# Three 130-column matmuls in place of two of 260 in the weight-stationary stages of a decoder trunk

## What was changed

Every product of the weight-stationary stages becomes three matmuls of 130 columns (128 in the own-token stages) into one PSUM sum: high x high, high weights x low activations, low weights x high activations (`PASSES`, the order of L297 and L554). Low x low is no longer computed. The `LOW` and `QL` copies, the sums of the two halves and the second residual add are gone. VectorE multiplies PSUM by `RSB` directly (two banks in one operation), and GpSimd takes over the low part of the inner activations of the first feed-forward. PSUM banks are released by that VectorE operation.

```diff
         def product(p, bank, col, tok, fresh=None, rows=range(KT)):
-            n = 2 * width(tok)
+            n = width(tok)
...
-                for w in range(2):
+                for w, a in PASSES:
                     c = k * 256 + col
-                    i = mm(PS[:, bank, 0:n], WR[:, p % RING, w, c:c + P], H[:, :, k, tok],
+                    i = mm(PS[:, bank, 0:n], WR[:, p % RING, w, c:c + P], H[:, a, k, tok],
...
         def down_part(sums, m, first, end, operand, n, ready):
-                for w in range(2):
-                    i = mm(PS[:, sums.banks[m % 3], 0:2 * n], WR[:, p % RING, w, c:c + P], operand(k),
+                for w, a in PASSES:
+                    i = mm(PS[:, sums.banks[m % 3], 0:n], WR[:, p % RING, w, c:c + P], operand(k, a),
...
 # scalar_program
-        def low(p, e, n):
-            act.wait_ge(w_used, p + 1)
-            if e >= 2:
-                act.wait_ge(e_sum, e - 1)
-            op(LOW[:, e % 2, :, 0:n], PS[:, 2 * (e % 2):2 * (e % 2) + 2, n:2 * n]).then_inc(e_low, 1)
...
 # vector_program
-        def q_sums(i):
-            dve.wait_ge(q_low, i + 1)
-            tt(QS[:, i, :, :], QL[:, i % 2, :, :], PS[:, q_banks(i), 0:FULL], ALU.add).then_inc(q_sum, 1)
+        def q_scaled(i):
+            dve.wait_ge(w_used, TQ + i + 1)
+            tt(QS[:, i, :, :], PS[:, q_banks(i), 0:FULL], RSB[:, T_FULL].unsqueeze(1).broadcast_to([P, 2, FULL]),
+               ALU.mult).then_inc(q_rs, 1)
...
-                    tt(X[:, m, tok], X[:, m, tok], PS[:, sums.banks[m % 3], 0:n], ALU.add).then_inc(x_half, 1)
-                for m in sums.tiles_of(i):
-                    dve.wait_ge(x_half, KT * sums.stage + m + 1)
-                    tt(X[:, m, tok], X[:, m, tok], PS[:, sums.banks[m % 3], n:2 * n], ALU.add).then_inc(x_add, 1)
+                    tt(X[:, m, tok], X[:, m, tok], PS[:, sums.banks[m % 3], 0:n], ALU.add).then_inc(x_add, 1)
...
-        def sums_of(e, n):
-            dve.wait_ge(e_low, e + 1)
-            tt(SUM[:, e % 2, :, 0:n], LOW[:, e % 2, :, 0:n], PS[:, 2 * (e % 2):2 * (e % 2) + 2, 0:n], ALU.add).then_inc(e_sum, 1)
+        def scaled(p, e, norm=None):
+            if norm:
+                dve.wait_ge(n_rs, norm + 1)
+            dve.wait_ge(w_used, p + 1)
+            tt(SUM[:, e % 2, :, :], PS[:, 2 * (e % 2):2 * (e % 2) + 2, 0:FULL],
+               RSB[:, T_FULL].unsqueeze(1).broadcast_to([P, 2, FULL]), ALU.mult).then_inc(e_rs, 1)
...
-            if j:
-                inner_lo(j - 1)
-        inner_lo(FF_TILES - 1)
...
 # gpsimd_program
-        def scaled(e, tok, norm=None):
-            n = width(tok)
-            if norm:
-                pool.wait_ge(n_rs, norm + 1)
-            pool.wait_ge(e_sum, e + 1)
-            tt(SUM[:, e % 2, :, 0:n], SUM[:, e % 2, :, 0:n], RSB[:, tok].unsqueeze(1).broadcast_to([P, 2, n]), ALU.mult).then_inc(e_rs, 1)
+        def inner_lo(j):
+            pool.wait_ge(act_hi, j + 1)
+            tt(A[:, j, 1, :], A32[:, j % 2, :], A[:, j, 0, :].bitcast(F32), ALU.subtract).then_inc(act_lo, 1)
...
         for j in range(FF_TILES):
-            scaled(j, T_FULL, 1 if j == 0 else None)
+            inner_lo(j)
```

More of the change, by code:

```diff
@@ L174, in decoder_kernel @@
     VTOK = sb("VTOK", [4, HKV * HD], F32)
-    QL, QS, QSQ = sb("QL", [2, 2, FULL], F32), sb("QS", [4, 2, FULL], F32), sb("QSQ", [2, 2, FULL], F32)
+    QS, QSQ = sb("QS", [4, 2, FULL], F32), sb("QSQ", [2, 2, FULL], F32)
     QN, Q1, Q2 = (sb(n, [2, FULL], F32) for n in "QN Q1 Q2".split())
@@ L180, in decoder_kernel @@
     A = sb("A", [FF_TILES, 2, FULL], F32R)
-    LOW, SUM = sb("LOW", [2, 2, FULL], F32), sb("SUM", [2, 2, FULL], F32)
+    SUM = sb("SUM", [2, 2, FULL], F32)
     A32, SG = sb("A32", [2, FULL], F32), sb("SG", [2, FULL], F32)
@@ L201, in decoder_kernel @@
         sem("k_" + s) for s in "ev sq ss mean pow bc n rot 1 2 r".split())
-    q_low, q_sum, q_rs, q_sq, q_ss, q_mean, q_pow, q_bc, q_n, q_rot, q_1, q_2, q_r = (
-        sem("q_" + s) for s in "low sum rs sq ss mean pow bc n rot 1 2 r".split())
+    q_rs, q_sq, q_ss, q_mean, q_pow, q_bc, q_n, q_rot, q_1, q_2, q_r = (
+        sem("q_" + s) for s in "rs sq ss mean pow bc n rot 1 2 r".split())
     v_ev, v_tr, v_tok = sem("v_ev"), sem("v_tr"), sem("v_tok")
@@ L207, in decoder_kernel @@
     o_hi, o_lo, x_add = sem("o_hi"), sem("o_lo"), sem("x_add")
-    e_low, e_sum, e_rs = sem("e_low"), sem("e_sum"), sem("e_rs")
+    e_rs = sem("e_rs")
     silu_done, mul_done, act_hi, act_lo = sem("silu_done"), sem("mul_done"), sem("act_hi"), sem("act_lo")
-    z_done, y_step, y_rs, d_done, x_half = sem("z_done"), sem("y_step"), sem("y_rs"), sem("d_done"), sem("x_half")
+    z_done, y_step, y_rs, d_done = sem("z_done"), sem("y_step"), sem("y_rs"), sem("d_done")
     xt_tr, xt_done, t_done, y_half, out_ready = sem("xt_tr"), sem("xt_done"), sem("t_done"), sem("y_half"), sem("out_ready")
@@ L306, in product @@
                     pe.wait_ge(n_lo, KT * fresh + k + 1)
-                for w in range(2):
+                for w, a in PASSES:
                     c = k * 256 + col
-                    i = mm(PS[:, bank, 0:n], WR[:, p % RING, w, c:c + P], H[:, :, k, tok],
-                           start=(k == 0 and w == 0), stop=(k == KT - 1 and w == 1))
+                    i = mm(PS[:, bank, 0:n], WR[:, p % RING, w, c:c + P], H[:, a, k, tok],
+                           start=(k == 0 and (w, a) == PASSES[0]), stop=(k == KT - 1 and (w, a) == PASSES[-1]))
             return i
@@ L321, in down_part @@
                     pe.wait_ge(*ready(k))
-                for w in range(2):
-                    i = mm(PS[:, sums.banks[m % 3], 0:2 * n], WR[:, p % RING, w, c:c + P], operand(k),
-                           start=(k == 0 and w == 0), stop=(k == sums.kt - 1 and w == 1))
+                for w, a in PASSES:
+                    i = mm(PS[:, sums.banks[m % 3], 0:n], WR[:, p % RING, w, c:c + P], operand(k, a),
+                           start=(k == 0 and (w, a) == PASSES[0]), stop=(k == sums.kt - 1 and (w, a) == PASSES[-1]))
                 if q % PER_PIECE == PER_PIECE - 1:
@@ L344, in q_project_first @@
             if i >= 2:
-                pe.wait_ge(q_sum, i - 1)
+                pe.wait_ge(q_rs, i - 1)
             product(TQ + i, q_banks(i).start, 0, T_FULL, rows=rows)
@@ L440, in scores @@
             if 1 <= u < 3:
-                pe.wait_ge(q_sum, u + 2)
+                pe.wait_ge(q_rs, u + 2)
             pe.wait_ge(q_r, i + 1)
@@ L476, in values @@
             m.then_inc(a_pv, 1)
-        o_operand = (lambda k: OH[:, :, k // 2, k % 2, :], FULL, lambda k: (o_lo, k // 2 + 1))
+        o_operand = (lambda k, a: OH[:, a, k // 2, k % 2, :], FULL, lambda k: (o_lo, k // 2 + 1))
         for u in range(N_UNITS + 3):
@@ L511, in gated @@
             split(p)
-            if e >= 2:
-                pe.wait_ge(e_sum, e - 1)
+            if e >= E_BB + 2:
+                pe.wait_ge(mul_done, MUL_CONV + e - E_BB - 1)
+            elif e >= 2:
+                pe.wait_ge(e_rs, e - 1)
             product(p, 2 * (e % 2), cols[0], tok, norm)
@@ L525, in tensor_program @@
         gated_tiles(GU0, 0, FF_TILES, T_FULL, 1)
-        down(SUMS_F0, lambda k: A[:, k, :, :], FULL, lambda k: (act_lo, k + 1))
+        down(SUMS_F0, lambda k, a: A[:, k, a, :], FULL, lambda k: (act_lo, k + 1))
         gated_tiles(CU, E_CU, KT, T_FULL, 2)
         gated_tiles(BB, E_BB, KT // 2, T_OWN)
-        c_operand = (lambda k: A[:, k, :, 0:OWN], OWN, lambda k: (act_lo, A_CONV + k // 2 + 1))
+        c_operand = (lambda k, a: A[:, k, a, 0:OWN], OWN, lambda k: (act_lo, A_CONV + k // 2 + 1))
         for first, end in ((0, KT - 2), (KT - 2, KT)):
@@ L631, in scalar_program @@
         op(FETCH[:], MH[:, 0:1], ACT.Exp)
[L633 to L637, removed]
         def q_squared(i):
@@ L646, in scalar_program @@
             split_hi(TQ + i + 3)
-            q_taken(i)
             if i == 0:
@@ L674, in scalar_program @@
                 exponentials(u)
-            if u == 0:
-                q_taken(3)
             if u == 1:
@@ L698, in scalar_program @@
         for j in range(FF_TILES):
-            low(GU0 + j, j, FULL)
             split_hi(GU0 + j + AHEAD)
@@ L718, in scalar_program @@
         for j in range(KT):
-            low(CU + j, E_CU + j, FULL)
             if j:
@@ L725, in scalar_program @@
         for c in range(KT // 2):
-            low(BB + c, E_BB + c, OWN)
             if c == 0:
@@ L859, in q_rotated @@
             tt(QR[:, i, :, :], Q1[:], Q2[:], ALU.add).then_inc(q_r, 1)
-        q_sums(0)
+        q_scaled(0)
         split_lo(TQ + 2)
@@ L867, in vector_program @@
         q_means(0, Q_SIDE)
-        q_sums(1)
+        q_scaled(1)
         dve.wait_ge(trig, 2)
@@ L874, in vector_program @@
         q_means(1, Q_SIDE)
-        q_sums(2)
+        q_scaled(2)
         q_sine(0)
@@ L905, in vector_program @@
             0: [lambda: q_normed(1), lambda: q_means(2, Q_SIDE)],
```

(27 more changed lines are left out.)

## What the kernel has to compute

```python
for i in range(DEPTH):                      # 2
    h = rms_norm(x, mix_norm[i])
    y = swa_sink_attention(h, ...) if i == 0 else short_conv_mixer(h, ...)
    x = x + y
    h = rms_norm(x, ffn_norm[i])
    gate, up = split(h @ w_gate_up[i], 2)
    x = x + (silu(gate) * up) @ w_down[i]
```

## Where the time went without the edit

| what | before |
|---|---|
| time, median of 3 | 421.23 us (419.63 to 434.92) |
| span of the profiled execution | 429.2 us, its slowest core |
| that execution's own time | not listed apart from the three times above |
| spans of its cores 0 to 3, clock | 427.4 to 429.2 us, 0.89 |
| spans of its cores 4 to 7, clock | 414.6 to 418.8 us, 0.96 |
| PE busy, matmuls | 395.0 us (92%), 3,048 |
| DVE busy | 317.1 us (74%) |
| ACT busy | 251.8 us (59%) |
| POOL busy | 171.4 us (40%) |
| DMA | 99.04 MB, mean 231 GB/s |

### Profiler output for the unedited kernel

One profiled execution on the slowest core, in us unless ns is written; L12 is line 12 of the kernel. 1 busy time (PEld: TensorE's weight loads), 2 busy tenths in 40 slices (PEclk: granted clock), 3 DMA queues, 4 the chain that ended last, 5 costly groups with the idle time before them and its releaser, 6 DMA issues.

```text
span 429.2 us, 7603 instructions; the slowest of 8 cores (414.6 to 429.2 us)
## 1 busy us (share of the span) xinstructions
PE 395.0 (92%) x3048; PEld 376.1 (88%) x3048; DVE 317.1 (74%) x455; ACT 251.8 (59%) x366; POOL 171.4 (40%) x135
## 2 busy tenths in 40 slices
PE   0699989699799999999799999999997999999997
PEld 0598867489799999999799999999997999999885
DVE  2785676948577787777896647897696887889981
ACT  3467366666466566575655434656753867778840
POOL 2218664534556666766211116785565000000000
PEclk9999995569999999999888888888888888899999
DMA  7999400445556787777799826776757699999931
GB/s 179 303 340 332 169 2 2 143 153 197 187 186 238 273 250 250 268 243 267 247 315 312 257 102 240 240 251 217 274 197 253 250 306 324 331 301 319 341 126 49
DMA packets 14434, 99.04 MB, mean 231 GB/s; under 512 B 1728, under 2 KB 1856, under 8 KB 2752
## 3 DMA queue, kind: packets, MB, share of 16 engines
q1 hardware_dynamic: 14400, 98.56, 67.9%
HBM read 98.03 MB, written 0.52 MB: 230 GB/s over the span
## 4 chain that ended last, share of the span: by engine, by line
PE 58%; POOL 22%; DVE 10%; issue 4%; ACT 3%; DMA 3%; SPq 0%; POOLq 0%; DVEq 0%; ACTq 0%
PE PS L554 15%; PE PS L309 15%; POOL SUM L1095 13%; PE PS L323 13%; PE PS L574 7%; POOL XSQ L1106 4%; PE PS L297 3%; DMA X<-in_x 3%; DVE SUM L946 2%; ACT SG L586 2%; POOL XSQ L1030 2%; DVE A L963 1%; DVE WR L764 1%; PE PS L448 1%; DVE PR L885 1%
## 5 line engine op out<-in xcount | busy, mean ns | idle before, releaser
L764 DVE TENSOR_TENSOR WR<-STG,WR 128x2048 fp32r<-128x2048 f32 x91 | 211.1, 2327 | 2.3 <-ACT WR L586 2.3
L586 ACT ACTIVATE WR<-STG 128x2048 fp32r<-128x2048 f32 (+1 forms) x93 | 175.7, 1892 | 21.5 <-DMA STG<-in_weights 10.5
L309 PE MATMUL PS<-H,WR 128*128 128x260 f32 (+1 forms) x1216 | 157.7, 292 | 0.3 <-ACT VTOK L586 0.3
L309 PEld LDWEIGHTS PS<-H,WR 128*128 128x128 f32 x1216 | 153.7, 198 | 2.3 <-issue 1.7
L1095 POOL TENSOR_TENSOR SUM<-SUM,RSB 128x260 f32<-128x260 f32 x30 | 76.5, 2551 | 41.3 <-DVE SUM L946 34.6
L554 PE MATMUL PS<-WR,H 128*128 128x256 f32 x528 | 71.6, 302 | 0.3 <-DVE H L775 0.3
L554 PEld LDWEIGHTS PS<-WR,H 128*128 128x128 f32 x528 | 70.2, 212 | 0.5 <-DVE H L775 0.5
L323 PE MATMUL PS<-A,WR 128*128 128x260 f32 (+1 forms) x480 | 65.3, 304 | 2.9 <-DVE A L953 2.8
L323 PEld LDWEIGHTS PS<-A,WR 128*128 128x128 f32 x480 | 64.5, 216 | 3.5 <-DVE A L953 3.2
L1030 POOL TENSOR_TENSOR XSQ<-X 128x130 f32<-128x130 f32 (+2 forms) x32 | 15.3, 488 | 65.0 <-DVE X L937 55.4
L574 PE MATMUL PS<-WR,A 128*128 128x512 f32 x132 | 31.0, 396 | 0.0
(11 more groups left out here) (102 smaller groups left out, 331.4 us busy)
## 6 DMA issues: line engine op xcount, KB each, us to landing
STG<-in_weights SPq DMA_DIRECT2D x91, 1024.0 KB, 6.3
X<-in_x SPq DMA_DIRECT2D x2, 516.0 KB, 8.2
STG<-in_weights SPq DMA_DIRECT2D x2, 512.0 KB, 10.2
out_x<-XT SPq DMA_DIRECT2D x2, 256.0 KB, 2.1
CONST<-in_constants SPq DMA_DIRECT2D x1, 322.0 KB, 14.1
POSI<-in_positions SPq DMA_DIRECT2D x1, 129.0 KB, 13.7
GT<-in_params SPq DMA_DIRECT2D x1, 45.5 KB, 2.0
```

The source lines that it names most:

```text
L309: i = mm(PS[:, bank, 0:n], WR[:, p % RING, w, c:c + P], H[:, :, k, tok], start=(k == 0 and w == 0), stop=(k == KT - 1 and w == 1))
L586: return nc.scalar.activation(dst, src, f, **kw)
L764: tt(WR[:, p % RING, 1, :], STG[:, p % STAGES, :], WR[:, p % RING, 0, :].bitcast(F32), ALU.subtract).then_inc(w_split, 1)
```

## Measured

Slower: a run takes 79.8% more time than it did.

The changed kernel takes 759.89 us (median of 4 executions, 754.59 to 767.91) against 420.6 us (median of 4, 419.63 to 434.92). That leaves 754.59 and 756.51 us, a mean of 755.6, against 419.63 to 421.23 us, a mean of 420.3: a ratio of 1.798 (95% interval 1.792 to 1.804), 335 us more. The forecast was 388 us. All eight cores are alike (738.4 to 752.8 us), and all have a mean granted clock of 0.60 to 0.62 in the profiled execution (754.59 us).

What follows compares the result with a forecast made beforehand. It took gate and up tiles as bound by an engine loop, the conv input by TensorE. Savings of 15 us (gate and up), 9 (down, conv input), 3 (projections) and 6 (handoffs, residual add), together 33 off 421, gave 388 us, range 374 to 428.

Steps and rivals of the forecast that it cites:

- I estimate 70 ns: In the gate and up tiles, a 130-column f32r matmul takes 70 ns, so 48 take 3.4 us a tile.
- small f32 passes at 67 to 70 ns: Nearest measured rows for a 130-column matmul: 16 passes of 65 columns in 1.07 us, 8 of two columns in 0.56 us.
- The rival that I named: A third matmul at 121 ns for each of 912 pairs adds 110 us, about 530 us; slower overall had 0.31.
- One of the two reasons I gave for it: A 130-column f32r matmul costs as much as one of 260 by its weight load or a slower narrow form.
- a loop through GpSimd's scaling: First feed-forward's gate and up tiles: a loop through engines takes 4.10 us a tile, 2.69 us of it GpSimd scaling.
- 15 us for the loop alone: Gain in 22 gate and up tiles, each going from 4.1 to 3.4 us: 15 us.

## Afterwards

### Why the prediction was wrong

Main cause, shown: a float32r matmul with a weight tile of 128 columns takes 256 cycles at 1.2 GHz though only 128 or 130 columns are streamed, and from about 102 to 652 us the matmuls ran at 1.2 GHz in place of 2.4. So each took 213.3 ns where 260 columns had taken 121 ns: 543 us for the 2,544 behind the query projections. The 1,696 of the kernel before took about 210 us there, an estimate from 22 gate and up tiles of 4.10 us and 121 ns for each of the other 992. The difference, 333 us, is nearly all of the 335 us measured.

- **The failed step: "I estimate 70 ns" for a 130-column matmul.** It rested on small f32 passes at 67 to 70 ns. Those load weight tiles of 64 and 65 columns and are plain f32, and I read them as the price of any small pass. With weight tiles of 64 columns in one stage the change's matmuls took 108 ns at 1.2 GHz, 130 cycles; with 128 columns 213.3 ns. The full weight tile sets the floor. At 2.4 GHz a matmul measured 111.7 ns, at which three products cost 335 ns against 242 for two of 260 columns: 85 us more for the 912 pairs, where the forecast had a saving. The Trainium skill, "TensorE: Matmul & The Clock Gate", section "LDWEIGHTS (loading the stationary operand)", puts the time of a weight load at the tile's columns over 1.2, in ns, whatever its rows: an estimate of 107 ns for 128 columns. The 111.7 ns at full clock are near that; at half clock the pace was 213.3 ns, so here it scaled with the clock.
- **The step that was missing: the clock.** I summed at the pace of 2.4 GHz. The attention leaves the clock at half in both kernels (0.50 from 80 to 92 us before and from 80 to 100 us after). Before, the 260-column matmuls of the output projection lifted it; the 130-column ones did not, and it stayed at half until the 256-column matmuls of the second feed-forward. When 192 of the 2,736 matmuls streamed their columns twice, 260 in all, the kernel took 496.8 us with those in the output projection and 508.6 us with those in the first four gate and up tiles, and all narrow matmuls behind them ran at full clock. So of the 335 us some 247 to 259 are the clock, and about 76 to 88 the rest: the floor times three products, less what the engines gain (85 less 9 is 76).
- **Count and width, each alone.** Three products of 260 columns took 513.7 us, two of 130 columns 574.7 us, the kernel before about 420. Neither paid as it ran. The second ran at half clock; at full clock its 111.7 ns a matmul would be a little less than 121, which no run shows for the whole kernel.
- **The rival that I named: a 130-column matmul costs as much as one of 260, about 530 us.** One of the two reasons I gave for it, the weight load, was right. At full clock it comes near: 111.7 ns against 121, and 496.8 us once the clock was lifted. It missed the clock, and so was some 225 us low.
- **What held:** a loop through GpSimd's scaling set the gate and up tile at 4.10 us. With two products of 260 columns and the changed work of the other engines a tile took 3.94 us, set by TensorE, and the kernel 410 us against about 419. That half of the change gains 9 us. The forecast had 15 us for the loop alone, as it took the tile to 3.4 us with a cheap third product.

### What to carry to other kernels

Price a matmul by the larger of its streamed columns and its weight load, and take the load from a row with the same weight tile and type. Before narrowing a stream, ask whether the columns that remain still cover the load. Where they do not, cutting columns saves little: here 130 columns took 111.7 ns at full clock and 260 took 121, so a second product cost 9 ns in the same matmul and 111.7 ns in one of its own. And read the granted clock at the start of a stage as well as in it: here 192 wide matmuls decided the pace of all that followed.

### What the runs showed of the hardware

- The same narrow matmuls ran at either level of the clock for hundreds of microseconds, with TensorE busy for 100% of the time in both cases: at 0.50 for over 540 us in the changed kernel, and at 1.00 for about 265 us behind 192 matmuls of 260 columns. They neither lifted the clock nor brought it down there.
- That does not hold everywhere. At 31 us of the changed kernel narrow matmuls started at 1.00, right behind 0.85 us of 2-column ones, and core 5 fell to 0.50 within 5 us, while the other seven cores, with the same instructions, stayed at 1.00. In the runs with some matmuls wide or half weight tiles, whose TensorE work up to there is the same, three cores (wide in the output projection), none (wide in four tiles) and two (half weight tiles) fell at that place. What decides it stays open.
- The floor was 256 cycles at 1.2 GHz for both 128 and 130 columns (213.3 ns), and 111.7 ns at 2.4 GHz, 5 ns above 256 cycles.
